# Reordered work at four seams, and a convolution tap moved from VectorE to ScalarE and an adding DMA

## The chip, the cores and the metric

One NeuronCore of a Trainium2 chip runs the whole program. Its engines are TensorE (PE in the rows below; PEld is its weight load), VectorE (DVE), ScalarE (ACT), GpSimd (POOL) and SyncE (SP); each takes its instructions in order and they meet through semaphores only. 16 DMA engines move data; SP and POOL issue most of the transfers, and only POOL's can add to what lies at the destination. The metric is the device time of one execution in microseconds, the median over several.

## The reference

Two transformer blocks on a sequence of 512 positions with 1024 channels, all in float32. The first block is a gated depthwise convolution, then a dilated attention, each followed by a gated embedding ("PLE"); the second a feed-forward layer, a mixer of sparse attention and an mLSTM, and another feed-forward layer. What the change touches is in the first block:

```python
def conformer_conv_branch(h, w_in, dw, dw_b, ln_g, ln_b, w_out):
    u = h @ w_in
    a, b, gate = jnp.split(u, [CONV_DIM, 2 * CONV_DIM], axis=-1)
    y = a * jax.nn.sigmoid(b)
    y = lax.conv_general_dilated(           # 31 taps, causal, each channel by itself
        y, dw[:, None, :].astype(y.dtype), window_strides=(1,),
        padding=((CONV_WIDTH - 1, 0),), dimension_numbers=('NWC', 'WIO', 'NWC'),
        feature_group_count=CONV_DIM) + dw_b
    y = layer_norm(y, ln_g, ln_b)
    y = jax.nn.silu(y) * jax.nn.silu(gate)
    return y @ w_out

def dilated_attention_branch(h, cos, sin, w_in, q_norm, k_norm, w_out):
    u = h @ w_in
    q, k, v, gate = jnp.split(u, [QKV_DIM, 2 * QKV_DIM, 3 * QKV_DIM], axis=-1)
    q = partial_rope(rms_norm(q.reshape(shp), q_norm), cos, sin)      # per head of 64
    k = partial_rope(rms_norm(k.reshape(shp), k_norm), cos, sin)
    ...                                     # three groups of banded attention, merged by their softmax sums
    y = o.reshape(B, S, ATTN_OUT_DIM) * jax.nn.silu(gate)
    return y @ w_out

def first_block(x, p, ...):
    for i in range(DEPTH):                  # i = 0: convolution, i = 1: attention
        h = rms_norm(x, norm_g[i])
        x = x + branch(h)
        gate = jax.nn.sigmoid(rms_norm(x, ple_norm_g[i]) @ ple_w_gate[i])
        x = x + (p[i] @ ple_w_proj[i]) * gate
    return x
```

## The kernel before

Everything is held transposed: channels on the 128 partitions, the 512 positions in the free dimension, so x is 8 chunks of 128x512. A matmul "tile" is 128 output channels: 8 blocks of input channels, and each block three float32r matmuls of 128x512, high weight by high x, high weight by low x and low weight by high x, which together keep float32 precision (24 matmuls a tile).

**Weights.** The order of the tiles is fixed. SP loads raw weights (512 KB a tile) into a ring of four slots. ACT *prepares* a tile (`prep`, `prep_hi` and `prep_low`): it rounds the raw weights into w_hi and writes their negative into w_lo; then POOL (`low`) issues a DMA that adds w_raw to w_lo, which leaves the low part. A slot's next raw load waits for that transfer. `prep` of tile n waits until PE is done with tile n - 4; PE's `tile` waits for the transfer (`lo_landed`). Where the program places its `prep()` calls on ACT among its other work is written out by hand, and so is the order on POOL.

**Stage 0, the convolution,** runs over 8 chunks c of channels. PE does three tiles for a chunk: "a" and "s" (one chunk ahead) and "g", then the three *near* taps (t = 2, 3, 4) as nine matmuls with diagonal matrices, into bank 5. ACT takes the sigmoid of s (`conv_gate`), DVE multiplies (L1315) and gets the chunk's y in cv_a, of which there are two. Of the 28 taps that PE doesn't do, ACT starts two running sums with the first two (L726; t = 0 and 1), and DVE adds the other 26, in turn to the two sums (L1329). ACT then splits y into a high and a low part for PE (cv_yh, cv_yl; `y_low` is POOL's adding transfer for the low part), prepares g's weights, makes the diagonals (`make_diag`), prepares the next chunk's a, takes the next sigmoid, prepares the next s, in chunks 2 to 5 converts a piece of the PLE input (pl_hi, pl_lo), and takes the SiLU of g. DVE adds the two sums and PE's near taps into cv_Y when it begins the next chunk (`add_sums`, `add_diag`, the semaphore y_done). POOL adds up cv_Y over the chunks with adding transfers into at_C (`channel_sum`), for the mean of the layer norm. The last chunk has a tile "d" of eight diagonal taps in place of the three.

**Stage 1** is the layer norm with the PLE projections as PE's filling; `projected(t)` copies them out of PSUM on ACT and spills two of them to HBM. **Stage 2** is the projection back to x: its first two tiles run block by turns as H arrives; DVE adds each tile to x, ACT and DVE split the new x (`new_x`, `split_x`), and DVE works out the rope angles between (`angles`), from the positions that ACT's last DMA of stage 1 brings.

**Stage 4, attention,** runs over 4 chunks of 10 tiles (slots j). Tiles 0 to 5 are q and k: ACT copies and squares, PE sums squares over a head, DVE computes the variance (`head_var`), ACT makes a first guess of its reciprocal root by Ln and Exp (`guess_var`, two instructions at L603 and L604), DVE refines it and applies the rope (L1141 to L1466). Tile 6 is the gate (DVE scales it at L1474, ACT takes the SiLU at L876, with a load of the activation table before and after it), tiles 7 to 9 are the values, which PE transposes (`turn_values`, L2084) after DVE scaled them (L1482). The last chunk's scores, exponentials (`exps`), transposes and their copies (`turned_out`, at_PT and at_raw) run at the end of the stage, between pieces of stage 5's projection (`first_projection`). **Stage 5** adds the projection to x in four pairs of tiles; **stage 6** is the second PLE gate.

The lines that matter here in stage 4 on ACT:

```python
if j == GATE_TILE:
    act.wait_ge(read_out, k.at(read_out))
    act.activation(at_SG[:, c % 2, :], at_SG[:, c % 2, :], ACT.Silu).then_inc(gated, 1)
    k.up(gated)
    logs()
```

`two_tiles` and `held_back(late, filling)` are there already and in use in stages 2, 3 and 6: two tiles in one go, where the first tile's last `late` blocks stand behind the first `filling` blocks of the second.

Of the kernel before, what the change touches and what calls it, by code (L numbers as in the profile page):

```python
# [20 lines left out]
S = 512  # L21
D = 1024
KC = D // P
# [135 lines left out]
def build(nc, weights, x_in, ple_in, pos_in, params_in, consts_in, masks_in, out, spill):  # L159
    ctx = ExitStack()  # L160
    with ctx:
# [118 lines left out]
        sum_landed = sem("sum_landed")  # L280
        ple_hi = sem("ple_hi")
# [203 lines left out]
        def _(pool):  # L485
# [12 lines left out]

            def channel_sum(c):

                pool.wait_ge(y_done, c + 1)
                if c == 0:
                    pool.dma_start(at_C[:, :], cv_Y[:, c, :]).then_inc(sum_landed, 16)
                else:
                    pool.wait_ge(sum_landed, 16 * c)
                    pool.dma_start(at_C[:, :], cv_Y[:, c, :], accum_op=ALU.add).then_inc(sum_landed, 16)
# [8 lines left out]
            for c in range(KC):  # L515
                y_low(c)
                for n in range(3 if c < KC - 1 else 2):
                    low(RING + 3 * c + n)
                if c in PLE_AT:
                    ple_low(PLE_AT.index(c))  # L520
                if c:
                    channel_sum(c - 1)
# [22 lines left out]
        def _(act):  # L545
# [107 lines left out]
            def adds_to_x(parts, hi, gain, squared=True, between=None, keep=False):  # L653
                for u in range(KC):
                    for _ in range(parts):
                        prep()
                    if between is not None:
                        between(u)
                    if squared:
                        new_x(u, 1, hi, gain, read_out)  # L660
                    if keep:
                        act.dma_start(spill[:, u:u + 1, :], X[:, u:u + 1, :]).then_inc(x_kept, 16)
# [57 lines left out]
            for c in range(KC):  # L720
# [13 lines left out]
                if c < KC - 1:  # L734
                    make_diag(c)
# [44 lines left out]
            for c in range(KC + 1):  # L780
# [14 lines left out]
                if c == KC:  # L795
                    projected(3)
# [13 lines left out]
            adds_to_x(1, G_hi, "ple_g0", between=angles)  # L810
# [37 lines left out]
            for c in range(4):  # L848
                a = c - 1
                for j in range(SLOTS):  # L850
# [4 lines left out]
                    if j - 1 in SUM_SLOT:  # L855
                        k.up(sq_used)
                        guess_var()
                    if j == 9:
# [15 lines left out]
                    if j == GATE_TILE:  # L874
                        act.wait_ge(read_out, k.at(read_out))
                        act.activation(at_SG[:, c % 2, :], at_SG[:, c % 2, :], ACT.Silu).then_inc(gated, 1)  # L876
                        k.up(gated)
                        logs()
                    elif j in V_TILES:
                        pass  # L880
                    else:
# [14 lines left out]
            prep()  # L896
            turned_out(3, 2)
            turned_out(3, 3)
            split(at_Yh[:, 3, :], 0)
# [4 lines left out]
            act.dma_start(pl_P1[:, :, :], spill).then_inc(restored, 16)  # L904
            for m in range(4):
                new_x(2 * m, 2, G_hi, "ple_g1", read_out)
                if m < 3:
                    prep()
# [207 lines left out]
        def _(dve):  # L1116
# [193 lines left out]
            for c in range(KC):  # L1310
# [10 lines left out]
                for n, t in enumerate(DVE_TAPS[c]):  # L1321
                    if n < 2:
                        dve.wait_ge(taps_begun, 2 * c + n + 1)
                        continue
# [438 lines left out]
        def _(pe):  # L1763
# [333 lines left out]

            for c in range(4):
                a = c - 1
                for j in range(SLOTS):  # L2100
                    first = c == 0 and j == 0
                    pe.wait_ge(read_out, k.at(read_out, -1))
                    tile([(slot_bank(j), True, True, blocks(H_hi, H_lo))], arrivals() if first else None)
                    k.up(read_out)
                    if first:
                        pe.wait_ge(x_summed, k.at(x_summed))
                        pe.matmul(residues(ps[:, 4, :]), ones, by_residue(var[:, :]), start=True, stop=True)\
                            .then_inc(x_totalled, 1)
                        k.up(x_totalled)
# [459 lines left out]
```

## Time and profile before

| | us |
|---|---|
| median of 3 runs | 1820.96 (1817.72 to 1821.96) |
| the profiled execution | 1821.26 |
| its span, first to last instruction | 1819.2 |
| PE busy | 1782.8 (98%) |
| ACT busy | 1133.6 (62%) |
| DVE busy | 900.3 (49%) |
| POOL busy | 314.6 (17%) |

Times are microseconds from the span's start. A row of a timeline or of the chain begins with its start and its duration; x and a number is how many instructions were merged into it. Matmuls are pipelined and their ends are modelled, so a busy PE isn't PE at its peak. PEclk is the granted clock of TensorE, 1.00 for 2.4 GHz and 0.50 for 1.2 GHz. The last column of a row of DMA issues is the time from issue to landing.

### The profile page before, as it was taken

The page shows a single profiled execution, that of the slowest core. Times are in us where ns is not written, and L with a number is a line of the kernel's source. Part 1 is how long each engine was busy: PE and PEld are TensorE (multiplying, and loading weights), DVE is VectorE, ACT ScalarE, POOL GpSimd, SP SyncE. Part 2 cuts the span into 40 slices and gives each one's busy share as a digit, 9 for nine tenths or more (in the row PEclk, how much of TensorE's full clock was granted, in tenths as well). Part 3 has the DMA queues.
Part 4 walks back from the last instruction along what each step waited for, and adds up shares of the span by engine and source line. Part 5 has one row for each costly group of instructions (what it writes and reads, how often), then busy time and mean ns, then how long its engine had stood idle before and what let it go on. Part 6 is the DMA issues. An engine that isn't in the chain of part 4 may idle for free.

```text
span 1819.2 us, 24236 instructions
## 1 busy us (share of the span) xinstructions
PE 1782.8 (98%) x8915; PEld 1412.3 (78%) x8915; DVE 900.3 (49%) x1588; ACT 1133.6 (62%) x1548; POOL 314.6 (17%) x409
## 2 busy tenths in 40 slices
PE   6999999999999999999999999999999999999999
PEld 4777677777787778888888876767777888888887
DVE  5999657747557674222211165696754432222100
ACT  5777768666667576655654476666675665666433
POOL 1222011322322011111111111001111111111111
PEclk9999999999999999999999999999999999999999
DMA  8798688765666587888889976545656988888897
GB/s 238 187 214 198 157 216 199 177 149 139 153 151 139 149 197 183 196 196 189 200 202 225 237 170 160 119 113 131 149 131 168 208 190 193 197 195 189 203 215 190
DMA packets 94039, 328.05 MB, mean 180 GB/s; under 512 B 12416, under 2 KB 12544, under 8 KB 93184
## 3 DMA queue, kind: packets, MB, share of 16 engines
q0 software_dynamic: 47440, 158.36, 47.1%
q1 hardware_dynamic: 43920, 157.57, 27.0%
q10 hardware_dynamic: 2592, 10.94, 1.6%
q8 instruction: 57, 0.93, 0.2%
q14 instruction: 30, 0.25, 0.0%
HBM read 162.45 MB, written 6.29 MB: 93 GB/s over the span
## 4 chain that ended last, share of the span: by engine, by line
PE 83%; DVE 11%; ACT 3%; issue 2%; DMA 1%; ACTq 0%; DVEq 0%
PE ps L1783 70%; DVE cv_acc L1329 3%; DVE tmp L1329 3%; PE ps L1800 2%; PE ps L1858 2%; DMA w_lo<-w_raw 1%; PE ps L2053 1%; PE ps L2065 1%; PE ps L2306 1%; PE ps L2267 1%; PE ps L2351 1%; PE ps L2364 1%; PE ps L1819 1%; PE ps L2021 1%; ACT w_hi L555 0%
## 5 line engine op out<-in xcount | busy, mean ns | idle before, releaser
L1783 PE MATMUL ps<-H_hi,w_hi 128*128 128x512 f32 x1272 | 509.9, 401 | 6.5 <-DMA w_lo<-w_raw 5.5
L1783 PE MATMUL ps<-H_lo,w_hi 128*128 128x512 f32 x1272 | 496.0, 390 | 0.0
L1783 PE MATMUL ps<-H_hi,w_lo 128*128 128x512 f32 x1272 | 495.9, 390 | 0.0
L490 POOL DMA_DIRECT2D w_lo<-w_raw x289 | 249.5, 863 | 1372.9 <-ACT w_lo L569 1336.7
L555 ACT ACTIVATE w_hi<-w_raw 128x1024 fp32r<-128x1024 f32 x292 | 306.7, 1050 | 113.7 <-PE ps L1783 111.7
L569 ACT ACTIVATE w_lo<-w_raw 128x1024 fp32r<-128x1024 f32 x292 | 305.1, 1045 | 0.0
L1783 PEld LDWEIGHTS ps<-H_hi,w_hi 128*128 128x128 f32 x1272 | 239.3, 188 | 66.8 <-issue 11.3
L1783 PEld LDWEIGHTS ps<-H_lo,w_hi 128*128 128x128 f32 x1272 | 239.5, 188 | 55.6 <-issue 7.2
L1783 PEld LDWEIGHTS ps<-H_hi,w_lo 128*128 128x128 f32 x1272 | 239.2, 188 | 50.5
L1182 DVE SCALAR_TENSOR_TENSOR X<-ps,X 128x512 f32<-128x512 f32 (+1 forms) x36 | 27.0, 751 | 246.6 <-PE ps L1783 237.7
L1783 PE MATMUL ps<-mid_hi,w_hi 128*128 128x512 f32 x352 | 136.9, 389 | 0.0
L1783 PE MATMUL ps<-mid_lo,w_hi 128*128 128x512 f32 x352 | 136.9, 389 | 0.0
L1783 PE MATMUL ps<-mid_hi,w_lo 128*128 128x512 f32 x352 | 136.9, 389 | 0.0
L1264 DVE TENSOR_TENSOR tmp<-ps,rx 128x512 f32<-128x512 f32 x44 | 30.4, 692 | 201.2 <-PE ps L1783 201.2
L555 ACT ACTIVATE mid_hi<-tmp 128x512 f32 x44 | 27.8, 631 | 145.9 <-DVE tmp L1268 145.9
L1783 PE MATMUL ps<-N_hi,w_hi 128*128 128x512 f32 x280 | 116.7, 417 | 0.0
L1783 PE MATMUL ps<-N_hi,w_lo 128*128 128x512 f32 x280 | 109.4, 391 | 0.0
L1783 PE MATMUL ps<-N_lo,w_hi 128*128 128x512 f32 x280 | 109.3, 390 | 0.0
L1259 DVE TENSOR_TENSOR sq<-ps,rx 128x512 f32<-128x512 f32 x44 | 30.4, 692 | 95.1 <-PE ps L1783 94.7
L1783 PEld LDWEIGHTS ps<-mid_lo,w_hi 128*128 128x128 f32 x352 | 66.1, 188 | 13.8
L1783 PEld LDWEIGHTS ps<-mid_hi,w_hi 128*128 128x128 f32 x352 | 66.1, 188 | 13.7
L1783 PEld LDWEIGHTS ps<-mid_hi,w_lo 128*128 128x128 f32 x352 | 66.1, 188 | 13.7
(375 smaller groups left out, 2685.7 us busy)
## 6 DMA issues: line engine op xcount, KB each, us to landing
w_raw<-weights SPq DMA_DIRECT2D x292, 512.0 KB, 4.6
w_lo<-w_raw POOLq DMA_DIRECT2D x289, 512.0 KB, 5.4
cv_yl<-cv_a POOLq DMA_DIRECT2D x8, 256.0 KB, 3.5
pl_P<-spill ACTq DMA_DIRECT2D x1, 2048.0 KB, 8.0
spill<-X ACTq DMA_DIRECT2D x8, 256.0 KB, 5.3
X<-spill ACTq DMA_DIRECT2D x2, 1024.0 KB, 5.7
out<-X SPq DMA_DIRECT2D x8, 256.0 KB, 5.6
at_C<-cv_Y POOLq DMA_DIRECT2D x7, 256.0 KB, 8.7
```

Source lines behind the costliest of these rows:

```text
L490: pool.dma_start(w_lo[:, u, :], w_raw[:, u, :], accum_op=ALU.add).then_inc(lo_landed[u], 16)
L555: return act.activation(out_ap, in_ap, ACT.Copy)
L569: act.activation(w_lo[:, s, :].bitcast(F32R), w_raw[:, s, :], ACT.Copy, scale=-1.0).then_inc(hi_done, 1)
L1182: dve.scalar_tensor_tensor(X[:, m:m + n, :], src, scale, X[:, m:m + n, :], ALU.mult, ALU.add)\
L1259: dve.tensor_tensor(sq[:, j, :], ps[:, bank_of(k.n["prep"] - AHEAD - 1), :], rx[:, :], ALU.mult).then_inc(scaled, 1)
L1264: dve.tensor_tensor(tmp[:, j, :], ps[:, bank_of(k.n["prep"] - AHEAD - 1), :], rx[:, :], ALU.mult).then_inc(read_out, 1)
L1329: dve.scalar_tensor_tensor(acc, a[:, 0:S - t], w, acc, ALU.mult, ALU.add).then_inc(dve_chain, 1)
L1783: mm = pe.matmul(ps[:, bank, :], w, x, start=first and n == 0 and q == 0, stop=last and n == len(blocks) - 1 and q == 2, skip_group_check= ...
L1800: mm = pe.matmul(ps[:, banks[which], :], w, x[:, b, :], start=b == 0 and q == 0, stop=b == KC - 1 and q == 2, skip_group_check=True)
L1819: pe.matmul(ps[:, s, :], w_hi[:, s, n * P:(n + 1) * P], x[:, n, :], start=n == 0 and x is H_hi, stop=False, skip_group_check=True)
L1858: pe.matmul(ps[:, bank, :], ones if lhsT is None else lhsT, sq[:, (k.n[sq_done] - 1) % 2, :], start=c == 0, stop=c == n - 1).then_inc(sq_u ...
L2021: return pe.matmul(ps[QB * b:QB * (b + 1), score_bank(a, u), at:at + P], at_raw[rows, q, r * P + QB * b:r * P + QB * (b + 1)], at_raw[rows ...
```

## The change

One of DVE's taps, the third of each chunk's list (t = 5), goes in chunks 0 to 6 to ACT, which multiplies it into the spare tile at_S, and to POOL, which adds at_S to cv_Y by a transfer once the chunk's sum is there. ACT waits for the previous chunk's transfer before it writes at_S, and the channel sum waits for it too. In attention the SiLU of the gate moves from the end of slot 6 into slot 7, behind the guess, and the first chunk's first two tiles become one `two_tiles` with the norm's total between. At the end of stage 1 one preparation goes ahead of the last copy (stage 2's first one falls away for it); at the end of stage 4 one goes behind the last two turned copies; in stage 5 the three preparations stand as two at the start and one before the third pair, where there was one behind each of the first three pairs.

```diff
--- before.py
+++ after.py
@@ -278,6 +278,8 @@
         diag_made = sem("diag_made")
         diag_out = sem("diag_out")
         sum_landed = sem("sum_landed")
+        third_made = sem("third_made")
+        third_added = sem("third_added")
         ple_hi = sem("ple_hi")
         ple_lo = sem("ple_lo")
         y_lo = sem("y_lo")
@@ -496,9 +498,17 @@
                 pool.wait_ge(y_hi, c + 1)
                 pool.dma_start(cv_yl[:, c % 2, PAD:PAD + S], cv_a[:, c % 2, :], accum_op=ALU.add).then_inc(y_lo, 16)
 
+            def third_tap(c):
+
+                t = DVE_TAPS[c][2]
+                pool.wait_ge(y_done, c + 1)
+                pool.wait_ge(third_made, c + 1)
+                pool.dma_start(cv_Y[:, c, t:S], at_S[:, t:S], accum_op=ALU.add).then_inc(third_added, 16)
+
             def channel_sum(c):
 
                 pool.wait_ge(y_done, c + 1)
+                pool.wait_ge(third_added, 16 * (c + 1))
                 if c == 0:
                     pool.dma_start(at_C[:, :], cv_Y[:, c, :]).then_inc(sum_landed, 16)
                 else:
@@ -514,6 +524,8 @@
                 low(n)
             for c in range(KC):
                 y_low(c)
+                if c:
+                    third_tap(c - 1)
                 for n in range(3 if c < KC - 1 else 2):
                     low(RING + 3 * c + n)
                 if c in PLE_AT:
@@ -650,9 +662,9 @@
                         prep()
                     new_x(u, 1, hi, gain, x_new, order)
 
-            def adds_to_x(parts, hi, gain, squared=True, between=None, keep=False):
+            def adds_to_x(parts, hi, gain, squared=True, between=None, keep=False, ahead=0):
                 for u in range(KC):
-                    for _ in range(parts):
+                    for _ in range(parts if u >= ahead else 0):
                         prep()
                     if between is not None:
                         between(u)
@@ -732,6 +744,12 @@
                 k.up(y_hi)
                 prep()
                 if c < KC - 1:
+                    if c:
+                        act.wait_ge(third_added, 16 * c)
+                    t = DVE_TAPS[c][2]
+                    act.activation(at_S[:, t:S], cv_a[:, c % 2, 0:S - t], ACT.Copy,
+                                   scale=col("taps", 32 * c + CONV_W - 1 - t)).then_inc(third_made, 1)
+                if c < KC - 1:
                     make_diag(c)
                 prep()
                 if c < KC - 1:
@@ -793,6 +811,7 @@
                 if c == 5:
                     prep()
                 if c == KC:
+                    prep()
                     projected(3)
                     act.dma_start(rp[:, 0, :].bitcast(I32), pos_in.to_broadcast([P, S])).then_inc(pos_loaded, 16)
             stage_end(act, "act", k, 1)
@@ -807,7 +826,7 @@
                     act.wait_ge(angles_used, 1)
                     act.activation(at_C[:, :], rp[:, 4, :], ACT.Sin).then_inc(angles_used, 1)
 
-            adds_to_x(1, G_hi, "ple_g0", between=angles)
+            adds_to_x(1, G_hi, "ple_g0", between=angles, ahead=1)
             stage_end(act, "act", k, 2)
 
             begin(k, 3)
@@ -855,6 +874,11 @@
                     if j - 1 in SUM_SLOT:
                         k.up(sq_used)
                         guess_var()
+                    if j == GATE_TILE + 1:
+                        act.wait_ge(read_out, k.at(read_out))
+                        act.activation(at_SG[:, c % 2, :], at_SG[:, c % 2, :], ACT.Silu).then_inc(gated, 1)
+                        k.up(gated)
+                        logs()
                     if j == 9:
                         values_out(c, 0)
                         exps(c, 0)
@@ -871,14 +895,7 @@
                         prep()
                     k.up(tile_done)
                     k.up(read_out)
-                    if j == GATE_TILE:
-                        act.wait_ge(read_out, k.at(read_out))
-                        act.activation(at_SG[:, c % 2, :], at_SG[:, c % 2, :], ACT.Silu).then_inc(gated, 1)
-                        k.up(gated)
-                        logs()
-                    elif j in V_TILES:
-                        pass
-                    else:
+                    if j in QK_TILES:
                         if j == 0 and c:
                             act.wait_ge(read_out, k.at(read_out, -1))
                         act.wait_ge(tile_done, k.at(tile_done))
@@ -893,19 +910,21 @@
             exps(3, 2)
             turned_out(3, 1)
             exps(3, 3)
-            prep()
             turned_out(3, 2)
             turned_out(3, 3)
+            prep()
             split(at_Yh[:, 3, :], 0)
             attention_over(k, unit=(m_done, e_done, t_done, pt_done, o_done), chunk=(n_done,))
             stage_end(act, "act", k, 4)
 
             begin(k, 5)
             act.dma_start(pl_P1[:, :, :], spill).then_inc(restored, 16)
+            prep()
+            prep()
             for m in range(4):
+                if m == 2:
+                    prep()
                 new_x(2 * m, 2, G_hi, "ple_g1", read_out)
-                if m < 3:
-                    prep()
             stage_end(act, "act", k, 5)
 
             begin(k, 6)
@@ -1322,6 +1341,8 @@
                     if n < 2:
                         dve.wait_ge(taps_begun, 2 * c + n + 1)
                         continue
+                    if n == 2 and c < KC - 1:
+                        continue
                     w = col("taps", 32 * c + CONV_W - 1 - t)
                     acc = running_sums(c)[:, n % 2, t:S]
                     if n > 3:
@@ -2095,18 +2116,23 @@
                                        skip_group_check=True)
                 return mm
 
+            def total():
+
+                pe.wait_ge(x_summed, k.at(x_summed))
+                pe.matmul(residues(ps[:, 4, :]), ones, by_residue(var[:, :]), start=True, stop=True)\
+                    .then_inc(x_totalled, 1)
+
             for c in range(4):
                 a = c - 1
                 for j in range(SLOTS):
-                    first = c == 0 and j == 0
-                    pe.wait_ge(read_out, k.at(read_out, -1))
-                    tile([(slot_bank(j), True, True, blocks(H_hi, H_lo))], arrivals() if first else None)
+                    if c or j > 1:
+                        pe.wait_ge(read_out, k.at(read_out, -1))
+                        tile([(slot_bank(j), True, True, blocks(H_hi, H_lo))])
+                    elif j == 0:
+                        pe.wait_ge(read_out, k.at(read_out, -1))
+                        two_tiles((slot_bank(0), slot_bank(1)), H_hi, H_lo, arrivals(), held_back(1, 4), total)
+                        k.up(x_totalled)
                     k.up(read_out)
-                    if first:
-                        pe.wait_ge(x_summed, k.at(x_summed))
-                        pe.matmul(residues(ps[:, 4, :]), ones, by_residue(var[:, :]), start=True, stop=True)\
-                            .then_inc(x_totalled, 1)
-                        k.up(x_totalled)
                     if j in V_SLOT:
                         turn_values(c, V_SLOT[j])
                     if j == 8:
```

## Rows read from the trace of the kernel before

**Rows 1.** The page, section 4: shares of the chain that ended last, by engine.
```profile
PE 83%; DVE 11%; ACT 3%; issue 2%; DMA 1%; ACTq 0%; DVEq 0%
```

**Rows 2.** Waits of PE: who for whom, us in total, times, longest.
```profile
PE ps L1783 <- DMA w_lo<-w_raw: 5.5, 7, 2.6
PE ps L1783 <- issue: 4.0, 2, 2.5
...
PE ps L2084 <- DVE tmp L1482: 2.6, 1, 2.6
PE ps L2065 <- ACT at_PT L555: 1.4, 1, 1.4
PE ps L1800 <- DMA w_lo<-w_raw: 1.2, 1, 1.2
PE ps L1783 <- DVE H_lo L1175: 1.0, 1, 1.0
```

**Rows 3.** Timeline of DVE, the taps of chunk 2: start, duration, line, operation.
```profile
77.26 16.85 DVE L1329 SCALAR_TENSOR_TENSOR cv_acc<-cv_a,par,cv_acc 128x507 f32<-128x507 f32 x26
```

**Rows 4.** Windows: us; busy PE, PEld, DVE, ACT, POOL; PEclk, DMA, GB/s.
```profile
96.29:115.31 19.02, 18.69 (x83) 15.09 (x82) 18.83 (x29) 14.73 (x23) 5.17 (x6) 1.00 0.91 204
176.90:180.30 3.40, 3.40 (x9) 2.72 (x10) 3.40 (x7) 2.57 (x4) 2.28 (x3) 0.57 1.08 211
237.82:241.23 3.41, 3.41 (x10) 2.67 (x9) 2.03 (x5) 2.52 (x3) 0.50 (x1) 0.50 1.03 244
```

**Rows 5.** The chain that ended last, end of the convolution: start, us, what.
```profile
174.35 2.54 issue
176.89 12.64 PE ps L1783 x48
```

**Rows 6.** Timeline of ACT, chunk 2 of the convolution.
```profile
75.73 1.43 ACT L726 ACTIVATE cv_acc<-cv_a,par 128x512 f32<-128x512 f32 x2 [3.52 <-DVE cv_a L1315]
...
77.59 0.62 ACT L730 ACTIVATE cv_yl<-cv_a 128x512 fp32r<-128x512 f32 x1
...
80.00 1.85 ACT L716 ACTIVATE cv_dg<-con,ex 128x128 fp32r<-128x128 f32 x6
...
88.62 1.28 ACT L747 ACT_TABLE_LOAD   x1
90.65 0.60 ACT L747 ACTIVATE cv_G<-ps 128x512 f32<-128x512 f32 x1 [0.75 <-PE ps L1783]
```

**Rows 7.** Timeline of POOL, the same chunk.
```profile
78.50 0.86 POOL L497 DMA_DIRECT2D cv_yl<-cv_a  x1 [8.25 <-ACT cv_yl L730]
...
87.85 0.84 POOL L490 DMA_DIRECT2D w_lo<-w_raw  x1 [2.95 <-ACT w_lo L569]
...
89.43 1.19 POOL L506 DMA_DIRECT2D at_C<-cv_Y  x1
```

**Rows 8.** DMA issues at 78.5, 80.4, 89.4 and 127.5: KB, us to landing.
```profile
cv_yl<-cv_a POOLq DMA_DIRECT2D x1, 256.0 KB, 3.2
w_lo<-w_raw POOLq DMA_DIRECT2D x1, 512.0 KB, 4.4
at_C<-cv_Y POOLq DMA_DIRECT2D x1, 256.0 KB, 8.7
at_C<-cv_Y POOLq DMA_DIRECT2D x1, 256.0 KB, 9.7
```

**Rows 9.** Timeline of ACT, end of stage 1.
```profile
224.42 1.92 ACT L555 ACTIVATE pl_raw<-ps 128x1024 f32<-128x1024 f32 x2
...
227.30 1.06 ACT L555 ACTIVATE w_hi<-w_raw 128x1024 fp32r<-128x1024 f32 x1 [0.96 <-ACT pl_raw L555]
```

**Rows 10.** Timelines of DVE and ACT, attention's first chunk, slot 7.
```profile
361.53 0.68 DVE L1148 SCALAR_TENSOR_TENSOR var<-ps,ex 128x512 f32<-128x512 f32 x1
...
363.59 0.63 ACT L603 ACTIVATE r<-var 128x512 f32<-128x512 f32 x1
```

**Rows 11.** The chain that ended last, end of attention.
```profile
617.57 1.04 ACT w_lo L569
```

## The prediction

> **What bounds the kernel now.** I read the chain that ended last first, then PE's waits, then the windows of the convolution. PE makes 83% of the chain, DVE 11% [rows 1]: time is won only where PE waits or runs slowly. The edits touch these waits [rows 2]: 5.5 us for weights in seven places (longest 2.6), one "issue" of 2.5, 2.6 at L2084, 1.4 at L2065, 1.2 at L1800, 1.0 behind H_lo. The 2.5 stands at 174.35, ahead of the last convolution tile [rows 5].
>
> DVE's 11% are the convolution: the 26 taps of one channel chunk take 16.85 us [rows 3] of a period of 19.02, in which PE is busy 18.69, ACT 14.73 and the DMA engines 0.91 [rows 4]. So DVE sets the period, PE has 0.3 us of slack, ACT 4.3, the DMA engines little.
>
> The clock matters too: behind the wait before 176.89 PE was granted 0.57, behind the 2.6 before 237.04 0.50, the lower of its levels, for 3.4 us, with 9 and 10 matmuls in them [rows 4]. Half of 3.4 us is 1.7; I count 1.7 where such a dip goes with its wait, and 1.5 where part may stay.
>
> **Convolution.** Removed: one of 26 taps on DVE in chunks 0 to 6, 16.85/26 = 0.65 us each [rows 3]. PE's 0.3 of waits and its own 18.4 us of matmuls leave about 0.6 of the 0.65. Added on ACT: a Copy like the second of the two taps, 0.65 (two overlap to 1.43 [rows 6]), and ahead of it a wait for the previous chunk's adding transfer, since at_S is one buffer. Added on POOL: seven adding transfers of 256 KB, each issued behind this chunk's y_low. POOL was idle there; its queue behind them is not.
>
> The wait decides. Count from the end of the y split, 77.59 + 0.62 = 78.21 [rows 6]. y_low is issued at 78.50 [rows 7] and lands 3.2 later [rows 8], that is at 3.5. The third tap stands behind it on POOL's queue; 256 KB more cost 4.4 - 3.2 = 1.2 [rows 8], so it lands at X = 4.7 with an empty queue. ACT asks for it at 80.00, when it would begin the diagonals [rows 6]: 1.8. It stands still for at least 2.9 us. Queued behind it on ACT: the tap, the diagonals, two weight splits, the sigmoid, the PLE conversions, the SiLU, and the next chunk's first two taps, for which DVE waits.
>
> ACT's loop from there, without rests: X + 0.65, then from 80.00 to the SiLU's end 88.62 + 1.28 + 0.60 = 90.50, then 78.21 - 75.73 = 2.48 from the taps to the y split: X + 13.6; in chunks without PLE conversions (two of 0.62, overlapped to 1.1) X + 12.5 [rows 6]. DVE alone would now need 18.4. So ACT is hidden up to X = 4.8, and beats the old 19.02 only up to X = 5.4.
>
> X doesn't stay at 4.7. In the trace the last weight split is issued at 87.85 and the channel sum, issued at 89.43 [rows 7], lands 8.7 later [rows 8], at 98.1, only 0.9 after the next y split (78.21 + 19.02 = 97.23). ACT's rests of 3.52 and 0.75 [rows 6] kept them apart. With these used up the next y split ends 5.4 after the last weight split, and the channel sum lands 5.15 after it. y_low wants the queue at 3.5 - 1.2 = 2.3, so it and the third tap come 2.85 late: X = 7.5; an earlier weight load relieves 0 to 1.2. Bounds of X: 3.5 (the third tap lands with y_low) to 10.5 (0.8 of issue and the latest channel sum's 9.7 [rows 8]). I take 7.3, nearest to the row as it stands. Sum against 19.02: chunks 0 and 1 -0.6 each; chunk 2, with the queue nearly empty, 18.6, -0.4; chunks 3 to 5 20.9, +1.9 each; chunk 6 (12.5 + 7.3) +0.8: +4.9. y_low of chunk 7 +0.5. PE then no longer waits 2.5 ahead of the last tile, so that dip goes: -1.7. Convolution +3.7. Each us of X is worth 4. The rest of it is free: the channel sum behind the last third tap lands some 13 us after the last y split, and its reader L1966 comes at 176.89 + 12.64 [rows 5], 16 after it.
>
> A page bears on the queue: the Trainium skill, "DMA: Bandwidth & Descriptors", section "Two DMAs through the same engine are not ordered", has it that descriptors of one queue on one engine start in order but are pipelined. The channel sum's 8.7 against y_low's 3.2 [rows 8] fits a queue in order. Without that order X would be 3.5 and the convolution 5.9 faster, the first rival's.
>
> **Layer norm to projection (237).** The split is put before the copies: ACT begins it at 224.42 instead of 227.30 [rows 9], 2.9 earlier, more than the 2.6 waited; the dip goes (1.5). The copies, the spill and the positions' DMA come 2.0 later; DVE's angles wait for the positions but have tiles of slack; the split after that comes 0.5 later, 0.3 of it on PE. -3.8 (bounds 0 and -4.3).
>
> **Attention's entry and SiLU (316, 370).** Two tiles together fill the 1.0 behind H_lo and end the second tile some 1.4 earlier; but the total comes behind four blocks of it, 1.5 later, and DVE's head chain, which sets the wait at L2084, starts only 0.4 earlier. SiLU behind the guess: var is done at 361.53 + 0.68, Ln ran at 363.59 [rows 10], behind SiLU and a table load: 1.34 earlier. PE is 1.4 early as well, so the wait shrinks only from 2.6 to about 2.3 and its dip may stay: -1.7, and half of 1.5: -2.5 (bounds -0.4 and -4.1). SiLU and two table loads now delay a weight split by 2.0; its tile starts over 15 us later. Were that cover gone, four chunks would cost 8.
>
> **End of attention, projection (617 to 655).** Two turned copies no longer stand behind a split that ended at 617.57 + 1.04 [rows 11]: -1.0 of the 1.4; its tile is wanted 12 us after. The two splits at the projection's start remove the 1.2 at L1800, -1.3 with the restart. They hold the first new x by 1.7 on ACT; its readers on PE begin 9 us later, otherwise it costs 1.7. Bounds 0 and -2.9.
>
> Seams: -3.8 - 2.5 - 1.0 - 1.3 = -8.6. With +3.7: -4.9 on the profiled execution's 1821.26 (span 1819.2 and 2.1 around it): 1816.4. The median of the runs is 0.3 below it: **1816.1**.
>
> **Rivals.** (1) ACT's wait is hidden (X up to 4.8): seven times -0.6, the last wait and its dip mostly gone, -5.9; with the seams -14.5: 1806.5. For it: 4.3 us of ACT rest [rows 4]. Against: the DMA share of 0.91 and the channel sum's landing.
> (2) Slower: the adding transfers meet the weight loads and the channel sum each chunk, X = 10.5: 3.2 more, four times, is +12.8 on +3.7, less 8.6: +7.9, 1828.9. It decides from X = 9.5 (no change at 8.5). For it: landings grew from 8.7 to 9.7 while DVE still held the period. Against: a longer period thins the traffic. Beside it stands the same page's "Queues, rings and completion order": each engine takes turns packet by packet between queues that have work; the trace's slower landings beside weight loads agree.
> (3) The seams' waits come back: the dip at 370 stays, the tile after 237 waits for its weights. Seams -5.0, total -1.3: 1819.7. For it: landings of 6 to 9 us when transfers bunch [rows 8]; against: all of these splits have time to spare.
>
> **Chances.** Forecast 0.45 (own range 1812 to 1819, from X of 6.3 to 8), (1) 0.25, (3) 0.20, (2) 0.10. 0.2% is 3.6 us. Faster: 0.30 of the forecast, all of (1), 0.05 of (3): 0.60. Same: 0.14 + 0.15: 0.29. Slower: 0.11. Range 1806 to 1822: below it half of (1), above it (2).
>
> **What would show it.** An ACT rest of 3 us and more before the third Copy; a period of about 18.4 in chunks 0 to 2 and 20.9 in 3 to 5; no wait of 2.5 at 174 and none at 237; L2084's wait 1.7 sooner; none at L2065 and L1800. A period of 18.5 throughout, or third taps landing under 5 us after the y split, would prove my X wrong, and with it most of the sum.

## The result, and the profile after

The changed kernel takes 1828.8 us (median of 6 runs, 1826.2 to 1832.5) where the old one takes 1821.3: ratio 1.0049, 95% interval 1.0036 to 1.0063. It is slower, where the prediction said 1816.1 and faster. The profiled execution took 1832.52, its span 1830.7. It is the slowest of the six, 3.7 above their median, so its trace shows a greater loss (a span 11.5 longer) than the times do (7.5 by the medians).

The shares of the chain that ended last, after, by engine; [rows 1] answer to it:

```profile
PE 82%; DVE 5%; ACT 5%; DMA 4%; issue 3%; POOL 1%; ACTq 0%; DVEq 0%; POOLq 0%
```

VectorE gave up 6 of its 11%, which is what the taps' line L1329 alone had before (3 and 3% for its two sums); ScalarE rose from 3 to 5% and DMA from 1 to 4%. The waits of PE, after, beside [rows 2]:

```profile
PE ps L1804 <- DMA w_lo<-w_raw: 16.7, 8, 3.8
...
PE ps L1804 <- issue: 4.3, 2, 2.8
...
PE ps L2105 <- DVE tmp L1503: 1.9, 1, 1.9
```

The waits at the seams (old L2065, L1800 and the 1.0 behind H_lo) are gone, L2084's (now L2105) is 0.7 shorter. But PE waits 16.7 for weights instead of 5.5; five of these waits, of 0.8 to 3.8, are new in the convolution, and the 2.5 ahead of the last convolution tile has become 2.8. ScalarE's timeline in chunk 4 after, beside [rows 6]:

```profile
118.98 0.62 ACT L742 ACTIVATE cv_yl<-cv_a 128x512 fp32r<-128x512 f32 x1
119.50 1.05 ACT L567 ACTIVATE w_hi<-w_raw 128x1024 fp32r<-128x1024 f32 x1
120.45 1.04 ACT L581 ACTIVATE w_lo<-w_raw 128x1024 fp32r<-128x1024 f32 x1
129.17 0.72 ACT L750 ACTIVATE at_S<-cv_a,par 128x507 f32<-128x507 f32 x1 [7.67 <-DMA cv_Y<-at_S]
129.79 1.85 ACT L728 ACTIVATE cv_dg<-con,ex 128x128 fp32r<-128x128 f32 x6
```

ScalarE stands still for 7.67 us ahead of the third tap's Copy, 1.8 behind the y split. The chain of the same stretch names what it waits for (start, us, what):

```profile
119.89 0.53 POOL cv_yl L499
120.43 8.72 DMA cv_Y<-at_S
...
129.17 0.04 ACT at_S L750
...
129.79 1.85 ACT cv_dg L728 x6
131.64 0.95 ACT w_hi L567
...
133.56 1.28 ACT L719
```

Transfer, Copy, diagonals, weight split, sigmoid: a loop in which VectorE no longer appears. The windows of that wait, of the rest of the period, and of the last tile's start, after, with the columns of [rows 4]:

```profile
119.89:129.15 9.26, 7.85 (x35) 6.17 (x33) 9.26 (x16) 1.61 (x2) 2.61 (x3) 1.00 1.10 248
129.15:142.65 13.50, 11.11 (x41) 8.94 (x42) 8.67 (x14) 13.42 (x22) 3.47 (x4) 0.87 0.67 141
194.14:197.55 3.41, 3.41 (x8) 2.73 (x9) 3.41 (x7) 0.00 (x0) 1.72 (x2) 0.50 1.07 211
```

The DMA engines' share is 1.10 while ScalarE waits and 0.67 while it works; their mean over the period, 0.84, shows neither. In the third row PE starts the last convolution tile at the lower clock, as before.

Ends of the y split, in ScalarE's timeline (old L730): before 40.13 and then every 19.02; after 40.62, 59.01, 77.36, 98.17, 119.60, 142.65, 165.49, 186.71, which is periods of 18.39, 18.35, 20.81, 21.43, 23.05, 22.84, 21.22. From the y split to the Copy: 5.0, 6.8, 7.9, 9.6, 9.4, 8.3 us in chunks 1 to 6. That is the prediction's X, the third tap's landing counted from the end of the y split. Its formula, X + 13.6 (12.5 in chunk 6), gives the measured periods of chunks 2 to 6 within 0.5.

The path through the program can be followed by how late four instructions start, against the same instruction of the kernel before (us, one profiled execution each; minus is sooner):

```
                        behind the    stage 2,       attention,        last
                        convolution   fifth new x    fourth values     new x
before, start           189.62        249.86         449.31            1816.10
changed                 +17.4         +17.2          +13.4             +11.5
convolution alone       +15.3         +14.0          +13.1             +12.8
seams alone              +0.7          -1.9           -4.8              -6.7
two buffers              -1.3          -4.0           -6.5              -8.2
later tap                -1.8          -4.6           -7.3              -9.0
third tap before y_low   +7.5          +5.4           +1.1              -0.8
four chunks, spill later -3.5          -7.8          -12.2             -14.1
seams, spill later       +0.2          -4.1           -8.5             -10.4
no third tap             -5.2          -8.3          -11.3             -12.9
```

In the changed kernel the convolution loses 17.4, the layer norm's seam gives 0.2, attention's entry and SiLU 3.8, and what stands behind, the end of attention and the projection in it, 1.9. Part of the first column, -1.1 to +0.6, comes from the start of the program, ahead of the first y split.

### The profile page after: what moved, and what is told of

It is laid out like the page before. It is cut to its first block, busy times and chain, and to the rows that moved or that the text cites. A ratio compares the mean times of both kernels' runs of the same rounds, so it can differ in the third digit from the quotient of the medians.

```text
span 1830.7 us, 24251 instructions
## 1 busy us (share of the span) xinstructions
PE 1787.1 (98%) x8915; PEld 1414.7 (77%) x8915; DVE 896.0 (49%) x1581; ACT 1138.2 (62%) x1555; POOL 322.0 (18%) x416
## 4 chain that ended last, share of the span: by engine, by line
PE 82%; DVE 5%; ACT 5%; DMA 4%; issue 3%; POOL 1%; ACTq 0%; DVEq 0%; POOLq 0%
PE ps L1804 69%; PE ps L1821 3%; DMA cv_Y<-at_S 2%; PE ps L1879 2%; DMA w_lo<-w_raw 1%; ACT w_hi L567 1%; ACT w_lo L581 1%; PE ps L2074 1%; PE ps L2086 1%; PE ps L2332 1%; PE ps L2293 1%; PE ps L2115 1%; PE ps L2377 1%; ACT cv_dg L728 1%; PE ps L2390 1%
## 5 line engine op out<-in xcount | busy, mean ns | idle before, releaser
L1804 PE MATMUL ps<-H_hi,w_hi 128*128 128x512 f32 x1256 | 504.7, 402 | 16.6 <-DMA w_lo<-w_raw 16.5
L1278 DVE TENSOR_TENSOR sq<-ps,rx 128x512 f32<-128x512 f32 x44 | 30.4, 692 | 95.1 <-PE ps L1804 94.7
```

The source lines that it names most:

```text
L1278: dve.tensor_tensor(sq[:, j, :], ps[:, bank_of(k.n["prep"] - AHEAD - 1), :], rx[:, :], ALU.mult).then_inc(scaled, 1)
L1804: mm = pe.matmul(ps[:, bank, :], w, x, start=first and n == 0 and q == 0, stop=last and n == len(blocks) - 1 and q == 2, skip_group_check= ...
```

## The experiments

Ratios are to the kernel before, run beside each; the us given with a ratio are worked out from it.

**The two halves apart.** One kernel has the diff's hunks of the seams only, the other those of the convolution only.

> Before with the changed seams alone; the convolution is the old one, all taps on VectorE. If the traces add up (the seams behind the layer norm took 6.1 us off, the layer norm's seam added 0.4): 5.7 below before, 1815.6. Rival: the layer norm's seam would have paid as forecast and was spoilt by the convolution's late end; then its wait ahead of the second projected tile (2.6) and the dip behind it are gone here, 3.8 more: about 1811.5.

> Before with the changed convolution alone, the old seams. If the two parts add up: 17 above before, 1838, with periods of 18.4 in the first two chunks and 21 to 23 behind them, third taps landing 5.0, 6.8, 7.9, 9.6, 9.4, 8.3 us after the y split. Rival, that the seams' earlier splits move weight transfers into the convolution's: the periods are shorter than in the whole change, and the sum is below 1832.

Seams alone: 0.9954 (0.9940 to 0.9967), 8.4 below before. Convolution alone: 1.0088 (1.0074 to 1.0103), 16.0 above, third taps starting 5.0, 6.2, 8.4, 8.1, 8.9, 8.2 after the y split. The loss is the convolution's, with or without the seams' splits; 1835.3 lies between the sum's 1838 and the rival's 1832, and the two halves together (+7.6) agree with the whole (+8.9) within their intervals. The seams pay what was forecast as a sum, and 2.6 of it at the layer norm's seam, where they paid 0.2 in the whole change: the first run's rival was nearer in time, but the wait ahead of the second projected tile is 1.6 there and not gone.

**Who waits, and where: another buffer, or another place.** First, the scratch alternates with an array that is free in this stage:

```diff
+        def third(c):
+            return rs[:, :] if c % 2 else at_S[:, :]
...                                             # third(c) stands for at_S in the Copy and the transfer
-                    if c:
-                        act.wait_ge(third_added, 16 * c)
+                    if c > 1:
+                        act.wait_ge(third_added, 16 * (c - 1))
```

> The whole change, but the third tap's scratch alternates between two arrays, so that ScalarE waits for the adding transfer of two chunks before and never for the last one. The same transfers in the same order on the queue. Theory 1 (the loss is ScalarE standing still for a transfer behind y_low): ScalarE's loop without that wait is 15.4 us, VectorE's 18.4 sets the period in all chunks; the y split of the last chunk ends some 17 us sooner than in the whole change and 4 sooner than before; time 1809 to 1812. Theory 2 (the seven 256 KB transfers themselves crowd the queue and make the y_low and weight transfers late, whoever waits): TensorE waits for weight and y_low transfers instead, periods stay above 20, time 1822 or more.

0.9950 (0.9936 to 0.9965), 9.1 below before. ScalarE's timeline of chunk 4 in this kernel:

```profile
113.43 1.04 ACT L584 ACTIVATE w_lo<-w_raw 128x1024 fp32r<-128x1024 f32 x1
114.38 0.71 ACT L753 ACTIVATE at_S<-cv_a,par 128x507 f32<-128x507 f32 x1
```

The Copy starts 1.8 behind the y split with no rest ahead of it, in every chunk. The same seven transfers cost 18 us less when nobody stands in line for them. Second, one scratch array as it was, but the wait and the Copy stand lower in ScalarE's order:

```diff
                 if c < KC - 1:
+                    make_diag(c)
+                prep()
+                if c < KC - 1:
+                    conv_gate(c + 1)
+                    prep()
+                if c < KC - 1:
                     if c:
                         act.wait_ge(third_added, 16 * c)
                     ...                         # the Copy into at_S
-                if c < KC - 1:
-                    make_diag(c)
-                prep()
-                if c < KC - 1:
-                    conv_gate(c + 1)
-                    prep()
```

> The whole change, one scratch array, the queue's order as it is; on ScalarE alone the wait and the third tap's Copy stand behind the sigmoid and the third weight split (9.3 us after the y split instead of 1.8). Theory 1 (it is the place of the wait: the diagonals, splits and sigmoid stood behind it): ScalarE's loop becomes X + 6.2 where it was X + 13.6, so X up to 12 is hidden; periods of 18.4 except where weights land late, as with two buffers; 1808 to 1812. Rival (transfers as such): periods of 20 and more, 1820 or more.

0.9961 (0.9949 to 0.9972), 7.1 below before; the time itself, 1813.8, is 1.8 above the expected band. ScalarE's timeline of chunk 3:

```profile
106.17 1.05 ACT L581 ACTIVATE w_lo<-w_raw 128x1024 fp32r<-128x1024 f32 x1
107.12 0.71 ACT L756 ACTIVATE at_S<-cv_a,par 128x507 f32<-128x507 f32 x1
```

The wait for the one buffer is still in ScalarE's order, the Copy now starts 8.1 to 12.5 behind the y split, and ScalarE rests ahead of none of the seven. So the cause is the place of the wait. Against two buffers (9.1 below) this place costs 2.0, which the intervals don't resolve.

**What the third tap could have won, and what its transfers cost.** The tap left out altogether, and the tap computed on ScalarE but never added:

```diff
-                if c:                                                 # both
-                    third_tap(c - 1)
...
-                    if c:                                             # both
-                        act.wait_ge(third_added, 16 * c)
-                    act.activation(at_S[:, t:S], ...)                 # no third tap only
```

> The whole change without the third tap anywhere (chunks 0 to 6 lack one of 31 taps): no Copy on ScalarE, no wait, no transfer, no VectorE instruction. What the convolution could win at most if the third tap cost nothing: periods of 18.4 set by VectorE, or 18.5 or more if TensorE sets them; time 1808 to 1811 by all theories. If it is above 1815, TensorE or the low transfers bound the convolution before the tap's cost comes in, and the edit had nothing to win.

> The whole change with ScalarE's Copy of the third tap kept, but its adding transfer, and so the wait for it, left out: chunks 0 to 6 lack one of 31 taps in the result. Theory 1 (ScalarE's own work is free, what is left of the loss in the two-buffer kernel is the 256 KB transfers on full DMA engines): ScalarE's 15.4 us stay under VectorE's 18.4, periods 18.36 throughout as without the third tap, time 1807 to 1808. Theory 3 (ScalarE's added work delays the weight splits by 0.65 each chunk and so the weight transfers): a period above 20 in chunk 5 or 6 as with two buffers, time 1809.5 or more.

No third tap: 0.9932 (0.9920 to 0.9945), the median 1807.5, 0.5 under the expected band. Copy without transfer: 0.9928 (0.9914 to 0.9941). Both have periods of 18.4 throughout, so ScalarE's work costs the loop nothing. (The profiled execution with the Copy does wait 2.3 ahead of the last tile, with the lower clock behind it, where the one without has no wait; the times don't tell the two kernels apart.) Against the seams alone that is 4.0 to 4.7 us, all that the edit had to win. With two buffers, the transfers take 3.3 to 4.0 of it back. The intervals overlap, but of the kernels run side by side all six executions without a third tap (1806.9 to 1808.3) were below all six with two buffers (1809.3 to 1814.4) and all six of the seams alone (1809.1 to 1814.6). Where the transfers cost, the traces must say. Windows of one period, without a third tap, with the Copy alone, and two of the two-buffer kernel (columns of [rows 4]):

```profile
95.78:114.14 18.36, 18.36 (x81) 14.92 (x80) 18.17 (x29) 14.73 (x23) 5.17 (x6) 1.00 0.94 211
```
```profile
94.22:112.59 18.37, 18.37 (x82) 15.08 (x81) 18.18 (x29) 15.36 (x24) 5.18 (x6) 1.00 0.94 219
```
```profile
94.21:112.57 18.36, 17.26 (x76) 13.94 (x75) 17.79 (x28) 15.33 (x24) 6.06 (x7) 1.00 1.03 229
131.24:153.30 22.06, 19.74 (x80) 15.78 (x79) 17.46 (x28) 15.20 (x24) 6.07 (x7) 0.92 0.98 217
```

With the transfer in it, the period of 18.4 that begins at 94.21 shows 1.03 of the DMA engines, where it showed 0.94 without. Two periods on, a weight transfer lands only 9.4 after its issue. The chain of that stretch:

```profile
133.42 9.42 DMA w_lo<-w_raw
142.84 0.14 issue
142.98 7.11 PE ps L1807 x23
```

PE waits 2.3 for it, the lower clock follows, and that period is 22.06, 3.0 above the old one: all that the five shorter periods before it had gained (95.1 - 92.1). Whether the engines as a whole or POOL's own queue hold that transfer isn't separated: the third tap stood ahead of it there (issued 132.07, landed 140.03), and of the 1.04 that the engines show in these 9.4 us POOL's queue makes 0.90.

**What makes the transfer land late.** Two changes of POOL's order alone, with one buffer and the wait where the change has it:

```diff
-                y_low(c)
                 if c:
                     third_tap(c - 1)
+                y_low(c)                         # swapped: behind the third tap
```
```diff
                 for n in range(3 if c < KC - 1 else 2):
+                    if n == 2 and c > 1:
+                        channel_sum(c - 2)       # one chunk later, behind two weights
                     low(RING + 3 * c + n)
...
-                if c:
-                    channel_sum(c - 1)
+            channel_sum(KC - 3)
+            channel_sum(KC - 2)
```

> The whole change with one scratch array as it is, but the third tap's adding transfer issued ahead of the chunk's y_low instead of behind it. Its sum and its tap are done some 1.4 us before the y split ends, so it needn't stand behind y_low. Theory 1: it lands 3 to 4.5 us after the y split instead of 5 to 9.6, ScalarE's loop stays under VectorE's 18.4 in most chunks, conv near the two-buffer kernel's: 1809 to 1813. Rival: a landing depends on all that is queued (channel sum, weights), not on y_low; X stays above 6, and y_low is later by the 256 KB: 1822 or more.

> The whole change, one scratch array, y_low ahead of the third tap as it is, but the channel sum is issued one chunk later and behind the second weight transfer, so that it has landed long before the next y split (in the changed kernel it is issued 3.4 us ahead of the y split and lands 5.4 behind it, with y_low 2.6 and the third tap 1.5 behind that). Theory 1 (what makes the third tap land 6.8 to 9.6 us after the y split is the channel sum ahead of it in the queue): X falls to 5 to 6, periods 18.4 to 19.5, time 1810 to 1814. Rival: whatever is ahead, 256 KB transfers among the weight loads land late, since the DMA engines are full: X stays above 7 and the time above 1820.

Swapped: 1.0005 (0.9996 to 1.0014), X 2.5, 3.4, 6.2, 7.2, 8.4, 6.6. Sum behind the weights: 1.0021 (1.0011 to 1.0031), X 5.0, 7.0, 8.5, 6.9, 7.5, 7.5. Each order takes 5 to 8 us off the changed kernel, and neither brings X under 6 from chunk 3 on: the theory that one neighbour in the queue makes X has fallen. The sum behind the weights also brings a cost of its own: its last two sums stand at the end of the convolution, and PE waits 2.6 for them at 200.08, a wait that no other kernel has. The swapped kernel in chunk 4, POOL and ScalarE:

```profile
110.42 1.21 POOL L516 DMA_DIRECT2D at_C<-cv_Y  x1
113.01 0.86 POOL L506 DMA_DIRECT2D cv_Y<-at_S  x1 [1.38 <-DVE cv_Y L1326]
114.15 0.86 POOL L499 DMA_DIRECT2D cv_yl<-cv_a  x1 [0.28 <-ACT cv_yl L742]
```
```profile
121.05 0.72 ACT L750 ACTIVATE at_S<-cv_a,par 128x507 f32<-128x507 f32 x1 [5.29 <-DMA cv_Y<-at_S]
```

The third tap is issued 0.85 ahead of the y split's end, and lands 8.0 later with the channel sum ahead of it and the weights around it. How the 8 divide between that sum and the engines' other work isn't settled; both changes of order together weren't run.

**Fewer transfers.** Two buffers, the third tap on ScalarE in chunks 0 to 3 only (`THIRD = 4`); and the same with the layer norm's spill moved:

```diff
-                if t >= 2:                     # projected(t)
+                if t == 2:
                     ...
                     act.dma_start(spill[:, 4 * (t - 2):4 * (t - 2) + 4, :], ...)
...
+                if u == 1:                     # stage 2, behind the second addition's weight split
+                    act.wait_ge(read_out, projected_at)
+                    act.dma_start(spill[:, 4:8, :], pl_raw[:, :, :])
```

> The two-buffer kernel, but only chunks 0 to 3 give their third tap to ScalarE and the adding transfer; 4 to 7 keep it on VectorE. In the two-buffer kernel the DMA engines were busy 0.99 and more from 94 us on and the y split of chunk 6 came 3.7 us late behind a weight transfer of 9.4. If those engines are the bound there: four periods of 18.4, then 19.0, no wait for weights over 1 us, no dip; the last y split 2.6 before that of the kernel with the seams alone, time 1808 to 1809. If the late weights come from something else, the wait near 143 stays and the time is 1810 or more.

> As the last one, and in the layer norm's seam the 1 MB spill of the last projected tile is issued one split later, behind the transfer of weights that the next tile waits for. With the seams alone that transfer was issued 2.2 us sooner than before and landed 0.24 sooner, beside the spill, and TensorE still waited 1.6. If the spill's packets are what holds it: it lands some 5 us after its issue, the wait of 1.5 goes, and the time is 1.5 under the last kernel's: 1807. Rival: the positions' transfer or the queue's own pace holds it and the wait stays: the same time as the last.

Four chunks: 0.9939 (0.9926 to 0.9952). Its periods are 18.39, 18.36, 18.35, 18.35, 19.36, 19.02, 19.03: the 22.06 is gone, as it must be if the transfers are too many, for the engines or for POOL's queue. But the profiled execution still waits 2.1 ahead of the last tile, and the lower clock that was expected to be gone follows; the median, 1809.9, is 0.9 above the expected band. In time it doesn't stand apart from two buffers in all seven (0.9950, intervals overlap). With the spill later: 0.9931 (0.9918 to 0.9944), 12.6 below before, the lowest ratio of the kernels that compute everything; 1807 was expected, 1808.7 measured, and the interval overlaps with that of four chunks.

**The layer norm's seam.** The spill alone moved on top of the seams, and the positions' transfer alone:

> The seams of the change alone, the convolution as before, with the spill one split later as in the best kernel so far. What is left of the gain if the convolution's edit is dropped: if the spill held the weight transfer here too, the wait of 1.6 ahead of the second projected tile goes, 1.5 below the seams alone: ratio to before 0.9945, 1810.5 by that, and the third tap in four chunks is worth the other 2.5. If the late landing was the positions' transfer, 0.9954 stays.

> The seams alone, with only the positions' transfer issued sooner, ahead of the copies of the last projected tile; the 1 MB spill stays where it is, 1.6 us behind the weight transfer. With the spill one split later the positions' transfer had moved ahead of that weight transfer as well, so that run moved two things. If the spill's packets held the weights: they land 9.2 after their issue as in the seams alone, TensorE waits 1.6, ratio 0.9954. If it was the positions' transfer: they land about 6 after it, the wait goes, ratio 0.994 as with the later spill.

Spill later: 0.9940 (0.9927 to 0.9953); against it, what the third tap in four chunks adds (0.9931) is less than these intervals resolve. Positions first: 0.9957 (0.9941 to 0.9974). The times can't tell the two apart; the traces can. With the seams alone the spill is issued at 228.98, behind the weights' 227.42 (ScalarE's timeline, and the landings of both):

```profile
228.98 0.33 ACTq L767 DMA_DIRECT2D spill<-pl_raw  x1
...
spill<-pl_raw ACTq DMA_DIRECT2D x1, 1024.0 KB, 7.9
w_lo<-w_raw POOLq DMA_DIRECT2D x1, 512.0 KB, 9.2
```

The chains of the stretch. Seams alone; positions first; spill later:

```profile
227.42 9.24 DMA w_lo<-w_raw
236.66 0.14 issue
236.79 8.43 PE ps L1784 x36
```
```profile
224.30 9.06 DMA w_lo<-w_raw
233.36 0.14 issue
233.50 4.56 PE ps L1785 x19
```
```profile
225.99 3.17 PE ps L1806 x14
229.16 15.90 PE ps L1789 x69
```

With the positions out of the way the weights still land 9.1 after their issue; with the spill later they land in 5.9 and the chain has no wait. The seam then gives 4.2 (4.3 with four chunks) instead of 2.6 to 2.8, more than the forecast 3.8. In both kernels with the later spill PE doesn't rest there, in every other one it does, 1.0 to 2.8. So it is the spill: issued 1.6 us after the weights, on another queue, it holds them by 3. How long it holds which transfer varies: with four chunks and the spill in its old place this one landed in 6.5 and the next in 7.8, with a wait of 1.5 for that. The landings agree with the Trainium skill, "DMA: Bandwidth & Descriptors", section "Queues, rings and completion order", where each DMA engine takes turns packet by packet between queues that have work: being issued first doesn't keep a later transfer of 1 MB off the engines.

## Why the prediction was wrong

The mechanism, ScalarE's loop, was right and its size wrong. ScalarE stands still for one buffer's transfer, the diagonals, splits and sigmoid stand behind it, the period is X + 13.6, and the point at which that loses is X = 5.4: all as written. The second rival (1828.9) gave nearly the time, and its reason, adding transfers that meet the weight loads and the channel sum, is what the traces show; but its X of 10.5 was not reached (6.8 to 9.6), and the last tile's y_low, its dip and the lost seam made up the rest, so that the time fits so closely is luck. From -4.9 to the trace's +11.5 are 16.4: about 8.0 are the periods, 3.3 y_low of the last chunk, 1.7 the dip, 2.6 the seams, 0.5 the start. Point by point:

- **X, the step that failed.** The sum took X at 4.7 to 5 in chunk 2 and 7.3 behind it: "chunk 2, with the queue nearly empty, 18.6, -0.4; chunks 3 to 5 20.9, +1.9 each; chunk 6 (12.5 + 7.3) +0.8". Measured are X of 6.8; 7.9, 9.6, 9.4; 8.3 and periods of 20.8; 21.4, 23.1, 22.8; 21.2. In chunk 2 the queue was not empty: the channel sum landed 3.3 behind the y split. From chunk 3 on the sum was put at 5.15 behind the y split and lands 3.9 to 5.4 behind it (4.4 in chunk 4), about as forecast or sooner. The two transfers behind it were put at 1.2 each, the difference between 512 and 256 KB on an empty queue [rows 8]; together they take 3.9 to 5.1. In chunk 4 y_low lands 3.6 behind the sum and the third tap 1.5 behind y_low. (The expectation of the run with the sum behind the weights has 5.4, 2.6 and 1.5 for this chain. The 5.4 is chunk 5's, and y_low lands 2.6 behind the sum in no chunk: 2.7, 3.6, 1.4, 2.8 in chunks 3 to 6.) That run also shows that the sum is only part of it: with the sum landed 3.0 to 3.8 ahead of the y split in chunks 3 to 6, X was still 6.9 to 8.5. The landings of the sum, y_low and the third tap of chunk 4, after, beside [rows 8]:

```profile
at_C<-cv_Y POOLq DMA_DIRECT2D x1, 256.0 KB, 7.9
...
cv_yl<-cv_a POOLq DMA_DIRECT2D x1, 256.0 KB, 7.7
cv_Y<-at_S POOLq DMA_DIRECT2D x1, 253.5 KB, 8.7
```

  A price from an idle queue was used where the DMA engines stood at 1.10. All periods together: +12.9 instead of +4.9.
- **y_low of the last chunk:** +0.5 forecast; it lands 7.0 after its issue where it took 3.2: +3.8.
- **The dip at 174:** -1.7 forecast; the wait ahead of the last tile stayed (2.8) and the dip with it [rows 4]: 0. The periods, y_low and a start 0.5 later make 12.9 + 3.8 + 0.5 = 17.2, the delay of the last tile's start (176.89 to 194.12); the forecast for it was 4.9 + 0.5, and +3.7 with the dip.
- **"the DMA engines little" slack:** 0.91 was a mean over the period, and the sum has no term for weights that land later by the added 256 KB. The two-buffer kernel shows that seven periods of 18.4 with them don't go through: the sixth took 22.06.
- **The first rival** needed X up to 4.8. Only the two kernels with no transfer reached its seven periods of 18.4; the one without a third tap is at 1807.5, near that rival's 1806.5.
- **Seams:** -8.6 forecast, 8.4 measured alone. By parts, in the trace of the seams alone: layer norm -2.6 (forecast -3.8: counted from the convolution's end the weights are issued 2.9 sooner, but land only 1.0 sooner, because of the spill); attention's entry and SiLU -2.9 (-2.5), though the dip behind L2084's wait stays in this trace; the rest -1.9 (-2.3). SiLU went behind the guess as drawn. ScalarE's timeline after, beside [rows 10]:

```profile
379.76 0.63 ACT L615 ACTIVATE r<-var 128x512 f32<-128x512 f32 x1 [4.48 <-DVE var L1167]
380.43 0.63 ACT L616 ACTIVATE r<-r 128x512 f32<-128x512 f32 x1
381.08 1.28 ACT L879 ACT_TABLE_LOAD   x1
```

- **The layer norm's seam in the whole change** is the one part of the seams that was lost, as the third rival had it for this tile. The chain there, after:

```profile
244.14 9.99 DMA w_lo<-w_raw
254.13 0.14 issue
254.27 7.78 PE ps L1804 x26
```

The moved transfer takes 10.0, PE waits 2.4, and the lower clock follows as before [rows 4]. The seams alone had 9.2, a wait of 1.6 and no dip. Why it is 0.75 more here isn't known.

## What to carry to other kernels

Before a wait goes into an engine's order, look at what stands behind it there, and put it at the last place from which the loop still closes: against a second buffer the same wait cost 18 us ahead of the diagonals and some 2 behind the sigmoid and the third weight split. A transfer's price is read from a row taken while the engines are as busy as they will be, and the busy share of DMA is to be read in the stretch where the transfer must land, not over the period. And an edit's greatest gain (here 4 us, the tap simply left out) is worth knowing before its costs are weighed: seven transfers of 256 KB took nearly all of it back even where nobody stood in line for them.

## What the runs showed of the hardware that was not expected

- The lower clock follows waits of the same length in some executions and not in others. Waits of 2.39 (254.27, changed), 2.32 (142.98, two buffers) and 2.11 (175.09, four chunks) were followed by a stretch of 3.41 us at the granted clock of 0.50, which is the lower level of 1.2 GHz. Waits of 2.83 (252.65, convolution alone) and 2.44 (107.14, later tap) were not. Windows behind the first of these and behind the 2.83:

```profile
255.58:258.99 3.41, 3.41 (x10) 2.64 (x9) 3.27 (x6) 1.54 (x3) 0.01 (x1) 0.50 0.96 262
252.65:256.00 3.35, 3.35 (x15) 2.76 (x16) 3.21 (x6) 2.69 (x4) 0.00 (x0) 1.00 1.09 179
```

  It isn't the place either. Ahead of the same instruction, the values' transposes in attention's first chunk (old L2084), PE waits 1.90 to 1.96 in twelve kernels; the dip follows in four (seams alone, two buffers, later tap, no third tap) and not in the other eight, the changed kernel among them. With the old seams a wait of 2.64 there was followed by it (before), one of 2.65 was not (convolution alone). A dip of 1.7 us can't be booked to a wait by its length, and in comparing two single traces a dip more or less isn't yet an effect of the edit.
- The 256 KB adding transfers from SBUF to SBUF landed 3.2 to 9.9 us after their issue (y_low early in the convolution; the channel sum in the two-buffer kernel), by what else the DMA engines had under way.
